# A two-layer transformer step on eight cores: norm outputs from ScalarE, first-head buffers in other places, rotary keys and pooling in another order

## The edit

Four things are changed. ScalarE instead of GpSimd writes H of block 0 after the mixer (`POOL_INPUT`). The pooling matmuls and their scalings run block by block instead of group by group. The rotation of block 0's rotary key on VectorE moves up, between the normalisations of the latents' last block. The first head's buffers get other addresses, so that they lie over latents of blocks that are done earlier; ScalarE and VectorE then wait for less before the list FIRST, the wait for the last outputs (`latents_left`) moves behind that list, the stores of the three blocks have a semaphore each, the second head's column of ones is written later, and GpSimd issues the onehot loads after the queries' norm instead of after the rotary keys.

```diff
-POOL_INPUT = ((1, 0), (3, 2))
+POOL_INPUT = ((3, 2),)
...
-        self.VH = [self.view(go + 29696 + i * 4224, (16, 132), BF16) for i in range(2)]
-        self.QT = [self.view(go + 38144 + i * 3072, (T,), BF16) for i in range(2)]
-        self.QR = [self.view(go + 44288 + i * 3072, (T,), BF16) for i in range(4)]
+        self.VH = [self.view(go + o, (16, 132), BF16) for o in (40064, 29696)]
+        self.QT = [self.view(go + 44288 + i * 3072, (T,), BF16) for i in range(2)]
+
+        self.QR = [self.view(go + o, (T,), BF16) for o in (50432, 53504, 33920, 36992)]
...
     def pool_mixer(self, e):
...
-        for c in range(KC):
-            self.pool_ln_input(e, 1, 0, c)
...
     def pe_mixer(self, e):      # and the same in act_mixer
...
-        for gi in range(4):
-            for tb in range(NTB):
+        for tb in range(NTB):
+            for gi in range(4):
...
     def pool_mla(self, e):
...
-        e.wait_ge(*self.krb_done.at(2))
+        e.wait_ge(*self.qn_done.at((2, 2)))
         for i in range(4):
             e.dma_start(out=self.QR[i][64:68, 0:1024], in_=self.dr['onehot']).then_inc(*self.onehot_in[i].up(0, 16))
+        e.wait_ge(*self.krb_done.at(2))
...
+    def dve_kr(self, e, tb):
+
+        sl = slice(tb * TB, (tb + 1) * TB)
+        a1, a2 = self.TA[0][0:64, :], self.TA[1][0:64, :]
+        e.wait_ge(*self.kr_raw.at(tb))
+        if tb:
+            e.wait_ge(*self.krb_done.at(0))
+        else:
+            e.wait_ge(*self.roc_in.at(0))
+            e.wait_ge(*self.ros_in.at(0))
+        e.tensor_tensor(out=a1, in0=self.KRraw[0:64, sl], in1=self.ROC[0:64, sl], op=ALU.mult).then_inc(*self.kr_cos.up(tb))
+        e.wait_ge(*self.filled.at(('krs', tb)))
+        e.tensor_tensor(out=a2, in0=self.ps[self.bank[('krs', tb)]][0:64, :], in1=self.ROS[0:64, sl], op=ALU.mult).then_inc(*self.kr_sin.up(tb))
+        e.wait_ge(*self.kr_sin.at(tb))
+        e.tensor_tensor(out=self.KRb[0:64, sl], in0=a1, in1=a2, op=ALU.add).then_inc(*self.krb_done.up(tb))
...
     def dve_mla_latents(self, e):
         for n in range(9):
             self.dve_ln_part(e, 3, 2, n, self.LATENT)
             if n in (3, 4):
                 self.dve_ckv_raw(e, 0, n - 3)
+            if n == 6:
+                self.dve_kr(e, 0)
...
             e.wait_ge(*self.kr_raw.at(tb))
-            if tb < 2:
...
+            if tb == 1:
+                self.dve_kr(e, tb)
...
     def act_attend(self, e):
-        self.latents_left(e)
+
+        e.wait_ge(*self.ckvb_done.at((1, 1)))
+        for tb in range(2):
+            e.wait_ge(*self.ockv_out[tb].at(0))
+        e.wait_ge(*self.qn_done.at((1, 2)))
         for kind, x in self.FIRST:
             self.act_ahead(e, kind, x, 0)
+        self.latents_left(e)
...
     def dve_attend(self, e):
-        self.latents_left(e)
-        for i in range(2):
-            o = e.memset(self.VH[i][:, :, 128:129], 1.0)
-        o.then_inc(*self.vh_ones.up(0))
+        e.wait_ge(*self.qn_done.at((2, 2)))
+        e.wait_ge(*self.krb_done.at(2))
+        e.memset(self.VH[0][:, :, 128:129], 1.0).then_inc(*self.vh_ones.up(0))
         for kind, x in self.FIRST:
             self.dve_ahead(e, kind, x, 0)
             if kind == 'r' and x % 2:
                 self.dve_rotated(e, x, 0)
+        self.latents_left(e)
+        e.memset(self.VH[1][:, :, 128:129], 1.0).then_inc(*self.vh_ones.up(1))
```

More of the change, by code:

```diff
@@ L274, in signals @@
         self.cckv_in, self.ckr_in = s('cckv_in'), s('ckr_in')
-        self.ockv_out, self.okr_out, self.y_out = s('ockv_out'), s('okr_out'), s('y_out')
+        self.okr_out, self.y_out = s('okr_out'), s('y_out')
+        self.ockv_out = [s('ockv_out%d' % tb) for tb in range(NTB)]
         self.filled = s('filled')
@@ L1120, in sp_mla @@
             e.wait_ge(*self.ckvf_done.at((tb, 1)))
-            e.dma_start(out=self.dr['ockvT'][:, sl].rearrange("(c p) t -> p c t", p=128), in_=self.CKVf[:, :, sl]).then_inc(*self.ockv_out.up(tb, 16))
+            e.dma_start(out=self.dr['ockvT'][:, sl].rearrange("(c p) t -> p c t", p=128), in_=self.CKVf[:, :, sl]).then_inc(*self.ockv_out[tb].up(0, 16))
             e.wait_ge(*self.kr_raw.at(tb))
@@ L1410, in pe_values @@
             e.wait_ge(*self.o_done.at((h, i // 2 - 1) if i else (h - 1, 5)))
-        if g == 0:
-            e.wait_ge(*self.vh_ones.at(0))
+        if i == 0 and h < 2:
+            e.wait_ge(*self.vh_ones.at(h))
         n_cols = 129 if i < 8 else 128
@@ L1474, in latents_left @@
         e.wait_ge(*self.krb_done.at(2))
-        e.wait_ge(*self.ockv_out.at(2))
+        for tb in range(NTB):
+            e.wait_ge(*self.ockv_out[tb].at(0))
         e.wait_ge(*self.okr_out.at(2))
     def act_attend(self, e):
-        self.latents_left(e)
+        e.wait_ge(*self.ckvb_done.at((1, 1)))
+        for tb in range(2):
+            e.wait_ge(*self.ockv_out[tb].at(0))
+        e.wait_ge(*self.qn_done.at((1, 2)))
         for kind, x in self.FIRST:
             self.act_ahead(e, kind, x, 0)
+        self.latents_left(e)
         for g in range(72):
```

## The program it belongs to

```python
def ffn_sub(x, shift, scale, gate, g, b, w1, w3, w2):
    h = modulate(x, shift, scale)                       # x * (1 + scale) + shift
    return layer_norm(ALPHA * x + 0.5 * gate * swiglu(h, w1, w3, w2), g, b)

# even layer: ffn_sub, mixer, ffn_sub; odd layer: ffn_sub, latent attention, ffn_sub
# mixer: proj = x @ w_in, split in u, gate, hp (512 each)
a = silu(layer_norm(depthwise_conv31(u * sigmoid(gate))))
b = concat([(window_mean_w(hp_g) - hp_g) @ pool_w[g] for g, w in enumerate((2, 4, 8, 16))]) * pool_scale
y = concat([a, b]) @ w_out
# latent attention, 8 heads
c_kv, k_rope = rms_norm(x @ w_dkv[:256]), x @ w_dkv[256:]   # both are outputs too; k_rope is then rotated
q = rms_norm(x @ w_dq) @ w_uq                               # 128 + 64 (rotary) per head
k_nope, v = c_kv @ w_ukv                                    # 128 + 128 per head
o = softmax((q_nope k_nope + q_rope k_rope) * scale) @ v;  y = o @ w_o
# after each sub-layer
x = layer_norm(ALPHA * x + gate * y)
```

## Where the time went without the edit

| | before |
|---|---|
| median of 3 runs | 2035.41 us |
| profiled execution | 2036.28 us |
| span of its slowest core (core 0) | 2034.7 us |
| spans of the 8 cores | 2023.3 to 2034.7 us |
| mean granted TensorE clock, by core | 0.987 to 0.992 |
| busy in core 0's span: TensorE | 1911.2 us (94%) |
| VectorE | 883.2 us (43%) |
| ScalarE | 788.3 us (39%) |
| GpSimd | 345.9 us (17%) |

### Its profile

The page is one execution under the profiler, slowest core; times in us unless marked ns, Lnnn a source line. Parts: engine busy times, 40 slices in busy tenths (PEclk is TensorE's granted clock), DMA queues, the critical chain, the costliest instruction groups (busy, mean ns, idle before and its releaser), DMA issues.

```text
span 2034.7 us, 31418 instructions; the slowest of 8 cores (2023.3 to 2034.7 us)
## 1 busy us (share of the span) xinstructions
PE 1911.2 (94%) x11195; PEld 932.0 (46%) x11195; DVE 883.2 (43%) x1357; ACT 788.3 (39%) x1189; POOL 345.9 (17%) x398
## 2 busy tenths in 40 slices
PE   2999999999879999999999999988999889999997
PEld 1444444446434444444444444434555434444446
DVE  1222224678574222246421115755776574212157
ACT  1222113455775111135511114556777485111135
POOL 1111015600110110145000024510000000000244
PEclk9999999999999999999999999988999999999999
DMA  9977764740332846516242220526777741422202
GB/s 179 198 126 106 111 94 74 117 77 2 53 57 50 133 81 111 95 36 94 41 73 50 43 43 1 90 55 118 134 134 138 130 82 28 76 50 43 43 37 89
DMA packets 162549, 167.52 MB, mean 82 GB/s; under 512 B 126360, under 2 KB 128860, under 8 KB 162144
## 3 DMA queue, kind: packets, MB, share of 16 engines
q0 software_dynamic: 31280, 119.22, 36.1%
q1 hardware_dynamic: 131120, 46.30, 10.8%
HBM read 245.83 MB, written 8.26 MB: 125 GB/s over the span
## 4 chain that ended last, share of the span: by engine, by line
PE 79%; DVE 6%; ACT 5%; DMA 5%; issue 4%; SPq 0%; POOL 0%; DVEq 0%; ACTq 0%; POOLq 0%
PE ps L698 43%; PE ps L712 22%; DMA big<-w_ada 3%; ACT big L1493 2%; PE ps L866 1%; PE ps L1468 1%; PE ps L821 1%; PE ps L375 1%; DMA big<-big 1%; DMA big<-xT 1%; PE ps L852 1%; PE ps L518 1%; PE ps L1181 1%; PE ps L1392 1%; PE ps L1393 1%
## 5 line engine op out<-in xcount | busy, mean ns | idle before, releaser
L698 PE MATMUL ps<-big 128*128 128x512 bf16 x4224 | 918.4, 379 | 4.1 <-DMA big<-w 3.2
L698 PEld LDWEIGHTS ps<-big 128*128 128x128 bf16 x4224 | 411.9, 98 | 499.3 <-issue 8.7
L757 DVE TENSOR_TENSOR big<-ps,big 128x512 bf16<-128x512 f32 x264 | 182.6, 692 | 689.5 <-PE ps L698 663.3
L712 PE MATMUL ps<-big 128*128 128x512 bf16 (+1 forms) x2288 | 459.7, 363 | 0.0
L738 ACT ACTIVATE big<-ps 128x512 f32<-128x512 f32 x264 | 157.3, 597 | 678.4 <-PE ps L698 678.4
L712 PEld LDWEIGHTS ps<-big 128*128 128x128 bf16 x2288 | 222.9, 98 | 230.6
L627 DVE SCALAR_TENSOR_TENSOR big<-ps,big 128x512 f32<-128x512 f32 (+1 forms) x152 | 109.5, 721 | 250.2 <-PE ps L712 210.7
L682 POOL DMA_DIRECT2D big<-w x88 | 47.4, 545 | 834.3 <-PE ps L698 301.1
L558 DVE TENSOR_TENSOR big<-big 128x512 f32<-128x512 f32 (+1 forms) x164 | 152.8, 932 | 25.8 <-ACT big L538 9.1
L1542 DVE TENSOR_REDUCE big<-ps 128x1 f32<-128x1536 f32 x64 | 112.4, 1756 | 55.4 <-PE ps L1393 53.4
L492 POOL TENSOR_TENSOR big<-big 128x512 f32<-128x512 f32 (+1 forms) x78 | 103.1, 1321 | 179.6 <-DVE big L627 179.3
(11 more groups left out here) (138 smaller groups left out, 1387.7 us busy)
## 6 DMA issues: line engine op xcount, KB each, us to landing
big<-w POOLq DMA_DIRECT2D x88, 512.0 KB, 7.7
big<-w_ada POOLq DMA_DIRECT2D x72, 512.0 KB, 9.9
big<-w POOLq DMA_DIRECT2D x32, 704.0 KB, 6.7
big<-xT SPq DMA_DIRECT2D x6, 1024.0 KB, 16.7
yT<-big SPq DMA_DIRECT2D x16, 256.0 KB, 2.0
big<-cp_w_in POOLq DMA_DIRECT2D x6, 512.0 KB, 13.9
big<-cp_w_out POOLq DMA_DIRECT2D x4, 512.0 KB, 18.3
big<-w_o POOLq DMA_DIRECT2D x4, 512.0 KB, 11.8
```

What stands on the lines that cost most here:

```text
L698: o = e.matmul(self.ps[b[m]], lhsT=self.WJ[j % NSLOT][:, m, k, :], rhs=self.H[:, k, sl], start=k == 0, stop=k == KC - 1)
L712: o = e.matmul(self.ps[b][:, 0:w], lhsT=self.WC[c][:, j, :], rhs=self.G[:, min(tb, 2), j, t0:t0 + w], start=j == 0, stop=j == NJ - 1)
L757: e.tensor_tensor(out=self.G[:, tb, j, :], in0=self.ps[self.bank[('up', f, j, tb, 1)]], in1=self.TA[self.ta[('up', f, j, tb)]], op=ALU.mul ...
```

## Timing with the edit

Change in run time: -0.37%.

The changed kernel takes a median of 2028.18 us against 2035.66 us of the kernel before, run in turn on the same chip: a ratio of 0.9963, 95% interval 0.9947 to 0.9979, so 7.5 us or 0.37% faster.

The account below looks back on a forecast made before the run. TensorE was taken to bound the kernel (94% of the span). The terms 5 + 2 + 0.9 - 0.4 = 7.5 us, all on the path to the end, gave 2028 us, range 2022 to 2033.5.

Parts of the forecast that it names:

- The part named as the largest: Start of attention: with the first head's buffers elsewhere ScalarE copies at once; 5 us gained.
- the four terms: Attention start 5 us, latents 2, even layer's pooling 0.9, ScalarE's norm outputs -0.4; sum 7.5 us, all on the path.
- the buffers that no longer lie over the last outputs: Start of attention: ScalarE's idle 5.21 us for the last key output's store ends; third block's pieces still late; 5 us.
- The rotary key: Latents: TensorE's 5.17 us wait for the sine product goes, most reappears; VectorE's copy moves up some 2 us; 2 gained.
- The step that TensorE's wait of 5.17 us for the rotary product would mostly come back a few matmuls later: Latents: next bank needs ScalarE's norm after VectorE's copy, so most of the wait reappears; 2 us gained.
- The reordered pooling: Even layer: first output group starts after four of twelve scalings that take 7.04 us together; 0.9 us gained.
- ScalarE's extra norm outputs: Even layer: eight more outputs, 5.6 us, on ScalarE, which has gaps; VectorE's products lose GpSimd's company; 0.4 us lost.
- The strongest way to a slower kernel: ScalarE's 5.6 us land whole on TensorE; first transposes share DMA with output weights, undoing attention's gain; about 2039 us; slower 0.06.

## Review

### Why the prediction was right, and which of its terms were not

The time was forecast at 2028 us and came out at 2028.18, 7.5 us faster as forecast. The part named as the largest is the one without which the gain is gone. That the total fits to 0.2 us is luck: the four terms, forecast at 5, 2, 0.9 and -0.4 us, measured 4.4, 0.7, 0 and -1.2, together 3.9 us, and the rest came from stages that the forecast left out. Nor is the 7.5 that sharp: its interval of the ratio, 0.9947 to 0.9979, is 4.3 to 10.8 us, and the whole change was run on one chip.

**The main cause: ScalarE no longer waits for the last outputs' stores at the start of attention.** The forecast took 5 us for the buffers that no longer lie over the last outputs. From the last latent matmul to the first scores the kernel before took a median of 18.1 us, the changed one 13.7: 4.4 us. That stretch was 13.7 to 13.8 us in each of three further kernels with the new buffers (the buffers and waits alone, the change with the norm outputs back on GpSimd, the change without the rotary key), and 16.9 to 18.1 in all without them. The change without the attention part took 0.9994 of the time before (0.9984 to 1.0005), so without it the change gains nothing that can be measured. With that part in company the ratios were 0.9963, 0.9975 and 0.9977.

The part alone is another matter. Its ratio, 1.0007 (0.9965 to 1.0048), settles nothing, but by the mean span of all cores it gained 1.3 us (0.5 to 2.2), against 4.1 us for the change without the rotary key, 4.7 us with the norm outputs back on GpSimd, and 0.2 us without the attention part. So the 4.4 us at the start of attention are shown, and most of them did not reach the end of the kernel when the part stood alone. The two kernels that gained over 4 us both hold the reordered pooling beside it; these two parts without the others were not run, so whether the pooling matters there or something else stays open.

Of the 4.4 us at the start of attention, a part is the wait and a part the clock. When TensorE's idle time in the kernel before was filled with 12 repeated matmuls, and nothing else was changed, the stretch took 16.8 to 17.2 us on all cores instead of 16.8 to 19.6. So the wait itself is worth some 3.3 us (17.0 less 13.7), and the rest is matmuls at the half clock, 1.2 GHz, behind it. The forecast took only the wait. In the kernel before, core 0, three matmuls behind TensorE's wait for the first copy take 1.44 us, where three at full clock take 0.81; the granted clock from 1366.2 to 1372.8 us is 0.50:

```profile
1366.94 1.44 PE L1329 MATMUL ps<-big 128*128 128x512 bf16 x3 [2.92 <-ACT big L1336]
...
1373.32 0.81 PE L1329 MATMUL ps<-big 128*128 128x512 bf16 x3
```

The stretch from the first scores on ran at a mean clock of 0.57 there, and on core 1, behind waits of about the same length (2.86 and 2.09 us), at 1.00:

```profile
core 0: us, PE busy (x) PEld busy (x) DVE busy (x) ACT busy (x) POOL busy (x), PEclk, DMA share, GB/s
...
1376.00:1392.00 16.00, 13.39 (x34) 4.29 (x35) 5.27 (x3) 5.85 (x7) 0.00 (x0) 0.57 0.59 112
...
core 1: us, PE busy (x) PEld busy (x) DVE busy (x) ACT busy (x) POOL busy (x), PEclk, DMA share, GB/s
...
1376.00:1392.00 16.00, 14.72 (x118) 8.59 (x119) 10.94 (x12) 10.78 (x11) 0.00 (x0) 1.00 0.72 128
```

The Trainium skill, "TensorE: Matmul & The Clock Gate", section "What's actually happening", says that the clock has two rates, full and half, and that the same kernel shows different numbers of slow matmuls at its start from run to run. The traces agree on the two rates (0.50 and 1.00 are the only ones in the traces of the kernel before and of the changed one); here the difference, from core to core, stands in the middle of the kernel.

**The rotary key: forecast 2 us, measured 0.7 to 1.0.** The step that TensorE's wait of 5.17 us for the rotary product would mostly come back a few matmuls later was right: 3.58 and 0.69 us of waiting for ScalarE stand there now. The size was off, because the forecast counted the earlier copy on VectorE and not the clock. Measured from the first latent matmul, the copy comes 3.1 us earlier (30.57 us instead of 33.69) and the second block's rotary matmuls start 3.3 us earlier (33.36 instead of 36.67). But now they stand right behind the wait, at the low clock: their two groups take 3.59 and 2.97 us. In the kernel before they took 1.91 and 1.89, and two earlier groups were slow instead, 3.57 and 2.71 us:

```profile
1340.52 2.71 PE L1181 MATMUL ps<-big 128*128 128x512 bf16 x8
...
1343.38 1.91 PE L1192 MATMUL ps<-big 128*64 128x512 bf16 x8
```

So on core 0, 4.27 of the 5.17 us of waiting came back, and the slow matmuls cost 2.8 us over the full clock where they had cost 2.5: 0.6 us are left. The rotary key alone shortened the latents from 49.6 to 48.6 us, and taken out of the change it gave 49.5 back.

**The reordered pooling: forecast 0.9 us, measured nothing.** The forecast let the first output group start sooner once four scalings of the pooled results suffice; in the old order block 0's last one is the tenth. But the group was not waiting for it. It took 2.75 us instead of 1.89, because most of its matmuls follow one another every 0.42 us, at a granted clock of 0.50 (1.2 GHz), until the clock rises. TensorE had idled 3.08 us before (kernel before, core 0):

```profile
513.60 4.05 PE L891 MATMUL ps<-big 128*128 128x512 bf16 x7 [3.08 <-ACT big L979]
517.78 2.75 PE L866 MATMUL ps<-big 128*128 128x512 bf16 x8
```

The start of that group is set by the banks of the twelve pooling matmuls, in either order: 5.12 us after ScalarE's first scaling before (517.78 less 512.66), 5.11 us after (515.84 less 510.73). With the pooling reordered and the norm outputs left on GpSimd, the mixer's output stage takes 88.0 us against 88.0 and 88.3 in the two profiles of the kernel before.

**ScalarE's extra norm outputs: forecast 0.4 us lost, measured 1.2.** VectorE's products did get shorter without GpSimd beside them (0.69 us, where five of eight had taken 1.07), but TensorE's long wait, which ended with VectorE, now ends with ScalarE, 1.3 us later: on core 0, 51.71 us after the first output matmul instead of 50.42. The output stage takes 89.2 to 89.5 us in the three kernels with the extra outputs on ScalarE and 88.0 to 88.6 in the six runs without them. Given back to GpSimd in the otherwise changed kernel, they brought it from 89.5 to 88.0.

**What the forecast left out: 2.4 us in the score loop.** The parts add up to 4.4 + 0.7 - 1.2 = 3.9 us. Of the rest, 2.4 us lie in the loop of scores (222.9 to 220.4 us) and 0.8 in the attention's outputs. The latter is scatter: that stage takes 65.3 to 66.9 us in the nine profiles, whatever parts they hold. The loop was 222.9 and 221.1 us in the two profiles of the kernel before, 222.1 with the rotary key alone, 221.5 with the attention part alone, and 219.9 to 220.7 in the other kernels, one of them with nothing but the twelve repeated matmuls. Two things vary. The first head, from its first maximum to the second head's, takes 28.0 us, or 31.9 to 32.5 where the clock falls; that came on three of eight cores in the first profile of the kernel before and on none in the second. And late in the last head one step, from the 67th maximum to the 68th, took a median of 5.7 and 4.6 us in the two profiles of the kernel before, 5.0 with the rotary key alone, and 2.7 us in the changed one. There TensorE waits for a transposed tile and its clock falls (kernel before, core 1), and in the changed kernel the waits are shorter and it does not (core 3):

```profile
1581.41 1.46 PE L1419 MATMUL ps<-big 128*128 128x129 bf16 x12 [2.32 <-DMA big<-big]
1582.67 0.63 PE L1392 MATMUL ps<-big 128*128 128x512 bf16 x1
```

```profile
1584.18 0.85 PE L1428 MATMUL ps<-big 128*128 128x129 bf16 x12 [1.59 <-DMA big<-big]
1584.87 0.38 PE L1401 MATMUL ps<-big 128*128 128x512 bf16 x1
```

What makes that transfer late in one kernel and not in another, in code that the change does not touch, stays open; the kernel with the twelve repeated matmuls had lost it as well (2.8 us). The traces hold a lead that no run tested: transfers of 16 KB of instructions run through the loop, and one starts two steps before the late one. In the kernel before, transposes issued within 2.5 us ahead of the start of such a transfer took a median of 4.5 us to land, the others 3.7 (93 and 523 on eight cores). Where the instruction stream is longer, they fall elsewhere: with the twelve repeated matmuls one of them comes some 6 us earlier in the loop, and the step from the 61st maximum to the 62nd takes 2.7 to 2.8 us instead of the 3.9 to 4.3 of all other profiles.

So about half of the 7.5 us lies in stages that the change alters, by mechanisms that the traces show; the other half is a difference whose cause was not found. On the two other chips the kernels with the attention part and all but one of the rest gained 4.7 and 5.1 us by their ratios (norm outputs back on GpSimd; without the rotary key).

**The strongest way to a slower kernel** was that the 5.6 us of ScalarE's extra outputs land on TensorE whole and that the early start is given back against the output weights' loads. (Eight outputs at two in 1.50 us would be 6.0; 5.6 is eight times 0.70, the distance of two starts. ScalarE's busy time grew by 5.7 us.) The first cost 1.2 us. Of the second there is a trace: the fourth step of the first head took 4.0 to 5.4 us on four of eight cores, 3.6 on the rest and 3.6 on all before, and on those four the last of the weights' loads landed during the step or at most 0.8 us ahead of it. It took back 1.8 us at most.

### What to carry to other kernels

Before a stage's buffers are laid over the last results of the one before, look which engine then waits for those results' stores: here a placement over results that were done earlier shortened the start of attention by 4.4 us, with no instruction removed. Then look at the end of the kernel too: with this part alone only 1.3 us arrived there. When a wait is taken away, look whether the next thing in line waits for a longer chain, and what runs right behind the new wait: the slow matmuls after it are part of its price. And read a group that takes longer than its kin by the spacing of its instructions: even spacing at half speed is the clock, and no reordering of what it seems to wait for helps.

### What the runs showed of the hardware that was not expected

The fall of TensorE's clock behind a wait of 2 to 3 us does not come every time. Behind the waits of 2.9 and 2.0 us at the start of attention, the first head ran slow on three of eight cores in one execution of the kernel before (32.5 us instead of 28.0) and on none in another. With the longer of the two filled with repeated matmuls it still ran slow on one core (31.9 us), behind 2.0 us alone.

DMA transposes that run beside a transfer of instructions land later: in each of the nine profiles the transposes issued within 2.5 us ahead of a transfer of 16 KB of instructions took a median of 4.3 to 4.7 us to land, the others 3.7.
